# Three streaming buffers and nine resident pieces for the weights of a PEER decoder trunk

**Profiler page.** One profiled execution on the slowest core, in us unless ns is written; L12 is line 12 of the kernel. 1 busy time (PEld: TensorE's weight loads), 2 busy tenths in 40 slices (PEclk: granted clock), 3 DMA queues, 4 the chain that ended last, 5 costly groups with the idle time before them and its releaser, 6 DMA issues.

```text
span 3259.5 us, 29611 instructions
## 1 busy us (share of the span) xinstructions
PE 2040.1 (63%) x9038; PEld 950.5 (29%) x9038; DVE 2235.9 (69%) x4995; ACT 829.3 (25%) x2489; POOL 2007.9 (62%) x2084
## 2 busy tenths in 40 slices
PE   7685466696764567587574557597774567632334
PEld 4542432244321333144331233143431233200001
DVE  3439968776678976858668887766679876675440
ACT  3311233223232141213222221313322221310211
POOL 1005466656657775756747775765757775776775
PEclk9788678798886768798797778798886678765558
DMA  8259799999999999999999999999999999999999
GB/s 241 95 204 382 256 394 409 409 408 395 398 409 409 404 392 409 409 408 408 404 410 409 392 408 409 409 408 392 408 410 407 383 409 404 409 409 407 404 409 362
DMA packets 345851, 1247.13 MB, mean 383 GB/s; under 512 B 39538, under 2 KB 39608, under 8 KB 344416
## 3 DMA queue, kind: packets, MB, share of 16 engines
q0 software_dynamic: 295744, 1075.38, 83.6%
q1 hardware_dynamic: 48656, 160.79, 13.1%
q10 hardware_dynamic: 1296, 9.08, 0.7%
HBM read 1238.90 MB, written 6.20 MB: 382 GB/s over the span
## 4 chain that ended last, share of the span: by engine, by line
DMA 31%; PE 22%; POOL 19%; DVE 18%; issue 9%; ACT 3%; DVEq 0%; POOLq 0%; ACTq 0%
POOL ring L472 19%; DMA ring<-in_peer_v,idxR 18%; DMA ring<-in_peer_u,idxU 11%; PE work L852 10%; DVE ring L1147 9%; PE accs L836 6%; PE work L822 3%; DMA wring<-in_w_out 1%; PE work L813 1%; DVE proj L1159 1%; DVE arena L1274 1%; ACT coefR L712 1%; PE work L964 0%; PE work L975 0%; DVE proj L1155 0%
## 5 line engine op out<-in xcount | busy, mean ns | idle before, releaser
L1147 DVE CUSTOM_DVE_ANT_0 ring<-ring,n2U 128x1024 f32<-128x1024 f32 x1024 | 1212.9, 1218 | 454.4 <-DMA ring<-in_peer_u,idxU 439.5
L472 POOL DMA_INDIRECT ring<-in_peer_u,idxU x1024 | 992.3, 969 | 701.4 <-issue 244.2
L472 POOL DMA_INDIRECT ring<-in_peer_v,idxR x1024 | 999.4, 976 | 500.3 <-issue 258.7
L836 PE MATMUL accs<-ring,wv 128*32 128x512 f32 x4096 | 734.1, 854 | 767.2 <-DMA ring<-in_peer_v,idxR 739.2
L852 PE MATMUL work<-wring,nT 128*128 128x449 f32 (+1 forms) x1152 | 533.2, 597 | 57.8 <-DMA wring<-in_w_out 26.5
L836 PEld LDWEIGHTS accs<-ring,wv 128*32 128x32 f32 x4096 | 152.9, 137 | 1263.4 <-issue 1089.7
L533 ACT ACTIVATE wv<-stack,coefR 128x32 f32<-128x32 f32 x1024 | 237.4, 309 | 410.8 <-PE accs L836 390.3
L852 PEld LDWEIGHTS work<-wring,nT 128*128 128x128 f32 x1152 | 226.0, 202 | 338.3 <-issue 248.4
L505 ACT ACTIVATE arena<-work 128x512 f32<-128x512 f32 (+3 forms) x208 | 111.2, 564 | 470.0 <-PE work L822 233.4
L852 PE MATMUL work<-wring,n2A 128*128 128x449 f32 x384 | 164.4, 551 | 0.0
L822 PE MATMUL work<-arena 128*128 128x128 f32 x768 | 121.2, 317 | 68.3 <-issue 65.5
(11 more groups left out here) (292 smaller groups left out, 2144.0 us busy)
## 6 DMA issues: line engine op xcount, KB each, us to landing
wring<-in_w_in SPq DMA_DIRECT2D x160, 449.0 KB, 6.6
wring<-in_w_out SPq DMA_DIRECT2D x64, 512.0 KB, 7.3
wring<-in_peer_wq SPq DMA_DIRECT2D x64, 512.0 KB, 7.7
ring<-in_peer_u,idxU POOLq DMA_INDIRECT x1024, 10.0
ring<-in_peer_v,idxR POOLq DMA_INDIRECT x1024, 11.3
held<-in_peer_wq SPq DMA_DIRECT2D x16, 512.0 KB, 11.9
arena<-keys_scr ACTq DMA_DIRECT2D x8, 1024.0 KB, 9.2
keys_scr<-ring SPq DMA_DIRECT2D x2, 1024.0 KB, 4.9
```

The lines of the kernel that those rows point to most:

```text
L472: nc.gpsimd.indirect_dma_start(ring[:, s * D:(s + 1) * D], None, table, bass.IndirectOffsetOnAxis(ap=idx, axis=0)).then_inc(row_in[s], 16)
L836: ins = nc.tensor.matmul(acc[c][quarter(r), :], wv[:, d * QUARTER:(d + 1) * QUARTER], ring[:, s * D + 512 * c:s * D + 512 * c + 512], star ...
L1147: V.tensor_tensor_reduce(out=rw, in0=rw, in1=n2U[:], scale=1.0, scalar=0.0, op0=ALU.mult, op1=ALU.add, accum_out=hid[:, kk:kk + 1]).then_i ...
```

**Old kernel.**

- median of 3 runs: 3260.36 us (3255.47 to 3260.6)
- profiled execution: 3261.52 us, span 3259.5 us
- busy: PE, DVE, ACT, POOL: 63%, 69%, 25%, 62%
- moved by DMA: 1247.13 MB, mean 383 GB/s
- of it by q0, the gathers of GpSimd: 1075.38 MB
- of it by q1, the loads of SyncE: 160.79 MB
- chain that ended last: DMA 31%, PE 22%, POOL 19%, DVE 18%, issue 9%

**Reference program.**

```python
def peer_ffn(x, w_q, sub_keys, u_tab, v_tab):
    q = (xf @ w_q).reshape(t, PEER_HEADS, 2, PEER_DKEY // 2)
    scores = jnp.einsum('thpd,hpnd->thpn', q, sub_keys)
    ...                       # top 16 of each half, top 16 of their sums: expert_idx, gates
    hid = jax.nn.gelu(jnp.einsum('td,thkd->thk', x_blk, u_tab[idx_blk]), approximate=False)
    coef = g_blk * hid
    out = jnp.einsum('thk,thkd->td', coef, v_tab[idx_blk])

for l in range(DEPTH):        # 2
    proj = rms_norm(h, attn_norm[l]) @ w_in[l]
    ...
    h = h + mixed @ w_out[l]
    h = h + peer_ffn(rms_norm(h, ffn_norm[l]), peer_wq[l], peer_keys[l], peer_u[l], peer_v[l])
```

**Change tried.** Of the query weights' first half, the eighth piece becomes resident beside the first, third, fifth and seventh; `wring` has three buffers in place of four, so that the memory used is the same. The prologue's tables are moved one piece earlier in SyncE's program, to stand behind three pieces of the first output product in place of four.

```diff
-HELD = (('wq', 0, 0), ('wq', 0, 2), ('wq', 0, 4), ('wq', 0, 6), ('wq', 1, 0), ('wq', 1, 2), ('wq', 1, 4), ('wq', 1, 6))
+HELD = (('wq', 0, 0), ('wq', 0, 2), ('wq', 0, 4), ('wq', 0, 6), ('wq', 0, 7), ('wq', 1, 0), ('wq', 1, 2), ('wq', 1, 4), ('wq', 1, 6))
 LEVELS = 7
-WSLOTS = 4
+WSLOTS = 3
...
-                if i == 4 * PIECES + 4:
+                if i == 4 * PIECES + 3:
                     tables()
```

**Effect.** The edit cost 0.8% of the run time.

The kernel with the change takes 3281.9 us (median; 3276.25 to 3287.17), the kernel before beside it 3255.35 us: a ratio of 1.008, 95% interval 1.0069 to 1.0092, so 26.5 us slower. The profiled execution has a span of 3277.1 us, 17.6 us longer than the one before; less than 26.5 us, since the traced execution of before was itself 6 us slower than its median and the one after 3 us faster. Times inside the traces are from these two executions.

What follows compares the result with a forecast made beforehand. The prediction took the DMA engines as the bound from about 400 us, and one serial chain through the first tile before that. Its terms, -7.7 + 10 + 2 + 4 = +8 us, gave 3268 us, range 3249 to 3288.

Steps and rivals of the forecast that it cites:

- The direction: Whole kernel: slower was given chance 0.48, within 0.2% 0.28, faster by over 0.2% 0.24.
- the bytes: Saturated stretch: six loads of 512 KB fall away, 3.15 MB, saving 7.7 us at 409 GB/s.
- the first tile: Input and output products before gathering at full rate: three buffers turn slower, adding 10 us and about 2 us.
- the term for the later tiles: Output products in the saturated stretch wait longer for their pieces; 4 us counted for all later tiles.
- the allowance for other waits: First tile's input product: other waits in the chain can hide some of 7 to 18 us, so 10 us taken.
- the row ring: Saturated stretch: gathered rows keep the DMA engines' queues filled while output products wait, so only 4 us counted.
- The rival: Shorter queue lands pieces faster, first product stays TensorE-bound, ring hides the rest: 3252 us; faster by over 0.2% given 0.24.

**Why the kernel became slower, and what the prediction had right.**

The main cause: three buffers can't cover the time that a piece of weights takes to land, so TensorE stops once in three pieces, in the input and the output products. (The query products, half of whose pieces or more are resident, hardly do: TensorE's waits for their streamed pieces are 2.3 us before and 2.7 us after in all.) With three buffers and the old eight resident pieces the kernel lost 27.2 us; with nine resident pieces and four buffers it won 9.0 us (3247.6 us); the change, nine pieces and three buffers, lost 26.5 us.

The forecast was 3268 us, 8 us above the 3260 us measured before it, in a range of 3249 to 3288 us; measured were 3281.9 us, 26.5 us above the kernel before beside it. The range held the result because it was wide. The direction, the bytes and the first tile came out as summed; the term for the later tiles was several times too small.

**The saved bytes** were put at 7.7 us: six loads of 512 KB at 409 GB/s. This was right: 9.0 us, interval 5 to 12, with four buffers. That kernel also leaves out two small loads of the prologue, 0.5 MB, and its first choice of experts came 4.3 us earlier in the trace, so not all of it need be the resident piece. With three buffers no gain from the bytes could be shown.

**The first tile** was put at 10 us for the input product and 2 us for the output product, on the ground that nothing is gathered yet, that the landing of a piece stays between 3.2 and 4.2 us, and that other waits hide a part. This was right: the landing stayed at its median of 4.2 us and three pieces took 6.0 us (2.0 us each, where 1.68 us had been read from the kernel before). The input product ended 11.8 us later, the output product began 8.7 us later and lasted 2.1 us longer, and the first choice of experts came 10.2 us late; the fourth buffer put back in the first tile alone gave 12.7 us. One step on the way was off, and the allowance for other waits made up for it. From 6.7 us for four pieces the prediction took 2.5 us for use and reissue, which at a landing of 4.2 us makes 2.2 us a piece and 18 us in all. But with four buffers TensorE, and not the landing, set those 6.7 us (the chain there is one run of 64 instructions, without a load in it); use and reissue are the 1.8 us that 6.0 leaves above 4.2.

The length of a landing bears on a page. The Trainium skill, in "SBUF — State Buffer", section "The DMA setup-cost knee", states a fixed part of about 2 us for a DMA beside the bytes over 436 GB/s; for a piece of 449 KB an estimate by that page is 3.1 us. The trace agrees for the shortest landing alone, 3.2 us; the median was 4.2 us in the first tile and 6.8 us once the gathers filled the engines, and the measured ones decide.

**The later tiles** were the step that failed: 4 us were allowed, since the row ring was to keep the DMA engines busy while the products waited. With the fourth buffer back for the later output products alone the kernel gained 11.3 us on the change, and for the later input products alone 6.5 us; the change is 34.3 us slower than the kernel with nine pieces and four buffers, and less the first tile's 12.7 us that is 21.6 us for the later tiles. Three things were missed.

- An output product grows by more than its waits. The seven behind the first tile last 42 us longer in the trace: 20.6 us of it is idle time, and 21.4 us is matmuls that take longer at a lower granted clock (0.93 before and 0.78 after in the sixth of the eight steps, where it fell after the waits of 3.06 and 2.35 us). The prediction had no term for the clock. No run holds the clock apart, so what it costs at the end isn't known.
- The ring is shorter than the wait. While a product is late, VectorE stands in front of its addition and takes no rows, and TensorE takes none either. In the sixth step after, VectorE's timeline has 13.38 us of idle time ahead of the addition:

```profile
2006.60 0.69 DVE L1365 TENSOR_TENSOR hbuf<-hbuf,work 128x512 f32<-128x512 f32 x1 [13.38 <-PE work L852]
```

GpSimd's timeline in the fourth and in the sixth step after (in brackets the idle time before a gather, and what ended it) shows that the gathers stop until a slot is free:

```profile
1254.70 0.94 POOL L472 DMA_INDIRECT ring<-in_peer_u,idxU  x1 [15.68 <-PE accs L836]
...
2013.66 0.94 POOL L472 DMA_INDIRECT ring<-in_peer_u,idxU  x1 [15.77 <-DVE hid L1147]
```

Before, in the same two steps:

```profile
1238.50 0.94 POOL L472 DMA_INDIRECT ring<-in_peer_u,idxU  x1 [8.85 <-PE accs L836]
...
1992.75 0.94 POOL L472 DMA_INDIRECT ring<-in_peer_u,idxU  x1 [8.92 <-DVE hid L1147]
```

The rows already queued cover a stop of 9 us: around the two stops of before, no window of 2 us falls below 401 GB/s. They cover most of a stop of 16 us, which fits that 6 us more in each output product cost far less than 6 us each. But behind the longer stops the rate falls. DMA share and GB/s in the last two columns, in windows of 2 us of the kernel after (PE, PEld, DVE, ACT and POOL busy time and the clock ahead of them):

```profile
1252.00:1254.00 2.00, 2.00 (x18) 0.42 (x16) 1.57 (x3) 0.00 (x0) 0.00 (x0) 1.00 0.60 193
1254.00:1256.00 2.00, 0.40 (x4) 0.00 (x0) 1.66 (x6) 1.35 (x3) 0.99 (x2) 1.00 0.88 317
2008.00:2010.00 2.00, 0.00 (x0) 0.00 (x0) 0.91 (x2) 1.03 (x2) 0.00 (x0) 0.87 1.02 408
2018.00:2020.00 2.00, 2.00 (x4) 0.74 (x3) 2.00 (x3) 0.00 (x0) 1.39 (x3) 0.57 0.98 369
```

Measured against 409 GB/s, the windows under it here are worth about 2 us in the fourth step and 0.5 us in the sixth, an estimate from such rows; the fourth buffer in the seven later output products was worth 11.3 us, 1.6 us each. It is these single stops that grew, and not the sum: GpSimd's waits for slots add up to 490 us before and 463 us after.

- The input products of the pairs and of the second tile were not in the sum at all. Before, a piece is used for 3.0 us (two tiles, 1.51 us each), and four buffers hide its landing; with three, TensorE waits at about every third piece. Its waits in the last pair, after:

```profile
2152.95 1.78 PE L852 MATMUL work<-wring,nT 128*128 128x449 f32 x4 [0.77 <-DMA wring<-in_w_in]
...
2162.98 1.78 PE L852 MATMUL work<-wring,nT 128*128 128x449 f32 x4 [0.71 <-DMA wring<-in_w_in]
...
2172.99 1.78 PE L852 MATMUL work<-wring,nT 128*128 128x449 f32 x4 [0.69 <-DMA wring<-in_w_in]
...
2180.25 1.77 PE L852 MATMUL work<-wring,nT 128*128 128x449 f32 x4 [0.96 <-DMA wring<-in_w_in]
```

The median landing in the saturated stretch, 6.8 us, and 3.0 us of use make 9.8 us a turn: 2.5 us a piece with four buffers, under the 3.0 that TensorE needs, and 3.3 us with three, over it. The trace agrees: 10.0 us from wait to wait for three pieces. The second to fourth input product of every pair last 24.3 to 24.4 us before and 26.3 to 28.5 us after. The same sum could have been made beforehand. The second tile's input product grew most, from 66 to 86 us, but most of that is taken up again: that tile's choice of experts comes 12.9 us late, where the first tile's came 10.2 us late.

**The rival**, that a shorter queue makes the pieces land faster and TensorE stays the limit (3252 us), fell: the median landing was 4.2 us in the first tile and 6.8 us from 330 us on, before and after alike. With nine resident pieces and four buffers the kernel did take a little less than that, 3247.6 us, but through a fourth buffer and not through faster landings.

What stays open: whether the bytes saved are worth anything with three buffers, how much of the later tiles' loss is the lower clock, and how the last 3.8 us of the 34.3 are shared.

**What to carry to other kernels.**

A ring of n buffers hides its loads only if n times the use of one piece is at least its landing and its use together; take the landing from the stretch in question, under its load (6.8 us here, not the 3.2 us of the shortest), and do the sum for each product that shares the ring. If it doesn't hide them, a piece costs about the landing and one use, divided by n: 6.0 us over three in the first tile and 9.8 us over three in the pairs, against 2.0 and 3.3 us measured. Here a buffer of 4 KB a partition was worth 27 us (with eight resident pieces) to 34 us as the fourth of a ring, and at most about 9 us as a resident piece. A full DMA queue hides a late engine only as long as the slots last: a delay must be followed to the engine that frees the slots.

**What the runs showed of the hardware.**

The landing of a piece didn't get shorter when fewer were in flight (median 4.2 us in the first tile and 6.8 us later, with three buffers and with four), so where TensorE waits for pieces, the weights come at one round of the buffers for each landing and use: with three buffers three pieces every 6.0 us in the first tile and every 10.0 us in the last pair. And the engines kept 408 to 414 GB/s for 12 us after the last gather was issued (issues stop at 1997.9 us, and the rate is still 408 GB/s at 2008 to 2010 us); the dip, to 369 GB/s, came at 2018 to 2020 us, when gathers were being issued again. The DMA share alone doesn't tell that the gathers have been stopped.

TensorE's granted clock fell within one product: 1.00 until the wait, then 0.60 and 0.55 in the two windows of 2 us behind a wait of 3.06 us in the sixth step after, and 0.50 to 0.57 over the 6 us behind a wait of 3.80 us in the fourth. A wait for a load so made the matmuls behind it longer as well.
